# Attention of a hybrid encoder block in two passes: maxima of the queries first, then scores with keys on partitions

## Chip, cores, metric

One Trainium2 chip, all 8 cores, one program in 8 copies. Each core computes 208 rows of the output and shares nothing with the others. The metric is device time in microseconds of the slowest core. TensorE, VectorE, ScalarE, GpSimd and SyncE are PE, DVE, ACT, POOL and SP in the profile. Engines wait for one another only by semaphores, which the code sets by hand.

## The reference

One layer of an encoder with two branches: attention with 8 query heads on 2 key heads (this change is in it), and an mLSTM. Both are projected, gated and merged, and a gated MLP follows. The attention, cut to what matters:

```python
q = rmsnorm(q.reshape(B, S, 8, 64), q_norm); k = rmsnorm(k.reshape(B, S, 2, 64), k_norm)
q = apply_rope(q, cos, sin); k = apply_rope(k, cos, sin)
q = q.reshape(B, S, 2, 4, 64).transpose(0, 2, 3, 1, 4) * 64 ** -0.5
s = jnp.einsum('bkgqd,bksd->bkgqs', qblk, k)
p = jax.nn.softmax(s, axis=-1)
o = jnp.einsum('bkgqs,bksd->bkgqd', p, v)
```

S is 512 for one request (3 cores) and 1024 for the other (5 cores). All data are float32.

## The kernel before

A core has 208 queries (`OWN`), in two halves of 104 (`QT`), and up to 1024 keys in 8 tiles of 128 (`NCT`). Products are made in fp32r on numbers split in two: a high part (ScalarE's copy rounds it) and a low part (VectorE subtracts the high part from the number). A product of two such numbers takes three matmuls (`mm3`, L200, lines L202 to L204), or two where high and low columns stand side by side (`mm3_wide`, L207: a product of 416 columns, L210, and one of 208, L211). A weight comes by DMA as a chunk of 128x1024 into one of 3 raw buffers; `high` (L728) makes its high part on ScalarE, `lower` (L1165) its low part on VectorE, each in a ring of 4. A ring place comes free when the product four chunks earlier is done.

The program is a fixed list on each engine. Around the attention it is:

- Keys are normed and turned (VectorE the even columns, GpSimd the odd, `rotate_even` L1188, `rotate_odd` L595), written twice side by side, transposed on TensorE (`turn_keys`, L1782) and split. Then the same for queries, where ScalarE writes the second copy (`repeat_queries`, L822). `k_stack` holds the keys' high part twice, on partitions 0 to 63 and 64 to 127, `q_stack` the queries' high and low part; `k_low` holds the keys' low part and, on partition 64, a mask of the keys, `q_main` the queries' high part and a row of ones. So two matmuls give one bank of masked scores. Queries carry a factor below zero: scores stand negated, and the greatest is a minimum.
- The attention loop (TensorE L1922 to L1937) runs over 16 units u = (head, half of the queries). `scores(u)`: 4 matmuls of 512 columns, queries on partitions. VectorE takes the minimum of 1024 columns (`least`, L1372), ScalarE the exponential with the minimum as bias and the sum of the row (`exponential`, L924). TensorE transposes the 104x1024 probabilities in two halves of four (`turn_probs`, L1897), ScalarE and VectorE split them out of PSUM (`keep_probs`, L931 and L1378), and `weigh` (L1906) multiplies them with the values, 8 pairs of 128 and 64 columns a unit. VectorE divides by the sum (`combine`, L1384: a reciprocal of one column and two operations on 64).
- Between these stands filling work: nine projections (`mo` 0 to 3 and `ga` 0 to 4), each a job of 8 units of `mm3_wide` (`attention_fill`, L130). Before a job starts, its predecessor must have been copied out of the one bank that all nine use (`unit`, L1810). With each finished job VectorE and ScalarE do `keep_job` and the high and low part of the chunk four places on.
- VectorE also has the scans of the mLSTM's gates in this loop, one of eight parts (`gate_scans`, L1410) behind each of the units 3 to 10.
- Behind the loop come the jobs `mk` 0 and 1, whose weight chunks `mkv` 0 to 3 are prepared by the loop's last jobs; the fourth takes the ring place of `ga` 4. Then the transposes of gate rows (L1944) and of the attention's output (L1953), and the mLSTM.

## Time and profile before

| what | us |
|---|---|
| median of 3 runs | 562.04 |
| lowest and highest | 560.36, 565.06 |
| profiled execution, core 3, first to last instruction | 559.3 |
| the other cores in it | 549.0 to 558.5 |
| TensorE busy | 508.6 (91%) |
| VectorE busy | 402.6 (72%) |
| ScalarE busy | 301.2 (54%) |
| GpSimd busy | 85.5 (15%) |

The span is that of the slowest core in one execution, the profiled one; all durations below are from it. It lies below the times of all three runs, which hold what comes ahead of the first instruction and behind the last as well. Shares are means over stages of different kinds. In a timeline of TensorE one matmul starts before the end of the one before it, so its cost in a sequence is the distance between starts and not the duration shown. The granted clock is 1.00 at 2.4 GHz and 0.50 at 1.2 GHz.

### The profile page before, as it was taken

To read this page: it belongs to the slowest core of one execution; us is meant where nothing else is said; L and a number is where in the kernel's file an instruction comes from. 1 tells how busy PE (TensorE), PEld (TensorE's weight loads), DVE (VectorE), ACT (ScalarE), POOL (GpSimd) and SP (SyncE) were. 2 spreads that over 40 slices of the span, in tenths; PEclk is the share of its full clock that TensorE was granted. 3 is DMA by queue.
4 is the path that set the end of the run, shared out by engine and by line. 5 is a ranking of instruction groups with operands and counts; after the bars stand their busy time and mean duration, and the time that the engine had idled before them with its cause. 6 is when DMAs were issued, how large, how long until landed. Compare 5 with 4: busy or idle time off the path is not lost.

```text
span 559.3 us, 8467 instructions; the slowest of 8 cores (549.0 to 559.3 us)
## 1 busy us (share of the span) xinstructions
PE 508.6 (91%) x3138; PEld 455.3 (81%) x3138; DVE 402.6 (72%) x706; ACT 301.2 (54%) x544; POOL 85.5 (15%) x101
## 2 busy tenths in 40 slices
PE   4679688988899999999999998877999999999994
PEld 4578586877899988898889896757988899888893
DVE  5983898789877342557588883777978777787774
ACT  6746547774455332544275463555666555656552
POOL 2753891000110400013201110001000000000000
PEclk9869877998789999999999999897999999999998
DMA  7551252411131100400034379653567676667731
GB/s 200 171 171 55 86 167 69 136 51 39 64 112 63 52 0 1 128 24 2 1 117 116 127 210 244 209 193 110 189 223 224 205 212 214 199 201 213 225 114 62
DMA packets 22472, 72.69 MB, mean 130 GB/s; under 512 B 3759, under 2 KB 4023, under 8 KB 22432
## 3 DMA queue, kind: packets, MB, share of 16 engines
q1 hardware_dynamic: 21568, 69.17, 40.1%
q0 software_dynamic: 864, 2.99, 2.0%
q8 instruction: 25, 0.41, 0.3%
q14 instruction: 15, 0.12, 0.1%
HBM read 71.29 MB, written 0.86 MB: 129 GB/s over the span
## 4 chain that ended last, share of the span: by engine, by line
PE 67%; DVE 14%; DMA 5%; POOL 5%; ACT 4%; issue 3%; SPq 0%; DVEq 0%; POOLq 0%; ACTq 0%
PE ps L210 16%; PE ps L202 12%; PE ps L204 12%; PE ps L203 12%; PE ps L211 8%; DMA w_raw<-in_weights 3%; DVE w_lo L1170 3%; DMA x_in_t<-in_x_t 2%; PE ps L1902 2%; PE ps L1913 2%; DVE own_x L1178 1%; DVE h L1174 1%; ACT w_hi L734 1%; DVE att_low L1375 1%; PE ps L2002 1%
## 5 line engine op out<-in xcount | busy, mean ns | idle before, releaser
L1170 DVE TENSOR_TENSOR w_lo<-w_raw,w_hi 128x1024 fp32r<-128x1024 f32 (+3 forms) x125 | 148.5, 1190 | 54.1 <-ACT w_hi L734 53.9
L210 PE MATMUL ps<-h,w_hi 128*128 128x416 f32 x512 | 163.8, 378 | 6.7 <-DVE w_lo L1170 2.9
L734 ACT ACTIVATE w_hi<-w_raw 128x1024 fp32r<-128x1024 f32 (+3 forms) x125 | 127.5, 1023 | 52.7 <-DMA w_raw<-in_weights 29.9
L211 PE MATMUL ps<-h,w_lo 128*128 128x208 f32 x512 | 135.3, 264 | 0.0
L210 PEld LDWEIGHTS ps<-h,w_hi 128*128 128x128 f32 x512 | 99.8, 195 | 11.6 <-issue 5.3
L211 PEld LDWEIGHTS ps<-h,w_lo 128*128 128x128 f32 x512 | 101.3, 198 | 1.4
L202 PE MATMUL ps<-w_hi,h 128*128 128x512 f32 (+3 forms) x208 | 75.7, 364 | 15.8 <-DVE h L1174 8.5
L204 PE MATMUL ps<-w_lo,h 128*128 128x512 f32 (+3 forms) x208 | 74.6, 359 | 0.0
L203 PE MATMUL ps<-w_hi,h 128*128 128x512 f32 (+3 forms) x208 | 74.6, 359 | 0.0
L202 PEld LDWEIGHTS ps<-w_hi,h 128*128 128x128 f32 (+1 forms) x208 | 41.8, 201 | 21.7 <-issue 13.2
L204 PEld LDWEIGHTS ps<-w_lo,h 128*128 128x128 f32 (+1 forms) x208 | 41.7, 201 | 5.4
L203 PEld LDWEIGHTS ps<-w_hi,h 128*128 128x128 f32 (+1 forms) x208 | 41.8, 201 | 4.7
L720 POOL TENSOR_TENSOR tail_rs<-tail_ms,minus_half 104x1 f32<-104x1 f32 x6 | 4.2, 699 | 209.0 <-DVE tail_ms L1619 209.0
L204 PE MATMUL ps<-w_lo,ff_hi 128*104 128x512 f32 x88 | 34.6, 394 | 0.0
L202 PE MATMUL ps<-w_hi,ff_hi 128*104 128x512 f32 x88 | 34.6, 394 | 0.0
L203 PE MATMUL ps<-w_hi,ff_lo 128*104 128x512 f32 x88 | 34.5, 392 | 0.0
L935 ACT ACTIVATE pT_hi<-ps 128x416 fp32r<-128x416 f32 x32 | 16.3, 516 | 28.1 <-PE ps L1915 27.8
L1300 DVE SCALAR_TENSOR_TENSOR far_k<-ps,k_scale,far_k 128x256 fp32r<-128x256 f32 x12 | 5.8, 483 | 31.3 <-ACT far_v L870 31.3
L1913 PE MATMUL ps<-v_both,pT_hi 128*104 128x128 f32 x128 | 28.0, 295 | 0.0
L1915 PE MATMUL ps<-v_both,pT_lo 128*104 128x64 f32 x128 | 25.9, 232 | 0.0
L1902 PE MATMUL ps<-ident,probs 104*128 104x104 f32 x128 | 19.5, 281 | 5.2 <-DVE pT_lo L1381 2.7
L1913 PEld LDWEIGHTS ps<-v_both,pT_hi 128*104 128x104 f32 x128 | 23.1, 181 | 0.0
(262 smaller groups left out, 1017.8 us busy)
## 6 DMA issues: line engine op xcount, KB each, us to landing
w_raw<-in_weights SPq DMA_DIRECT2D x114, 512.0 KB, 4.2
x_in_t<-in_x_t SPq DMA_DIRECT2D x7, 512.0 KB, 6.0
w_raw<-in_weights SPq DMA_DIRECT2D x8, 256.0 KB, 3.5
negA<-negA_scratch POOLq DMA_DIRECT2D x1, 832.0 KB, 5.1
x_own<-in_x_rows POOLq DMA_DIRECT2D x1, 832.0 KB, 11.3
out_y<-y_n SPq DMA_DIRECT2D x4, 208.0 KB
w_raw<-in_weights SPq DMA_DIRECT2D x2, 408.0 KB, 8.5
x_in_t<-in_x_t SPq DMA_DIRECT2D x2, 256.0 KB, 3.5
```

Of the source, the lines that this page charges most:

```text
L202: pe.matmul(out, w_hi, x_hi, start=first, stop=False, skip_group_check=True)
L203: pe.matmul(out, w_lo, x_hi, start=False, stop=False, skip_group_check=True)
L204: return pe.matmul(out, w_hi, x_lo, start=False, stop=last, skip_group_check=True)
L210: pe.matmul(out, w_hi, x, start=first, stop=False, skip_group_check=True)
L211: return pe.matmul(out[:, 0, :], w_lo, x[:, 0, :], start=False, stop=last, skip_group_check=True)
L734: act.activation(w_hi[:, c % RING, 0:width(c)], raw[:, c % RAW, 0:width(c)], ACT.Copy).then_inc(w_hi_done, 1)
L935: act.activation(pT_hi[:, half, :], ps[:, 4 + half, 0:4 * QT], ACT.Copy).then_inc(p_hi_done, 1)
L1170: dve.tensor_tensor(w_lo[:, c % RING, 0:n], raw[:, c % RAW, 0:n], w_hi[:, c % RING, 0:n].bitcast(F32), ALU.subtract).then_inc(w_split, 1)
L1300: dve.scalar_tensor_tensor(out=far_k[:, part % 2, 1, :, :], in0=src[:, 0:2 * MD].rearrange("p (h d) -> p h d", h=2), scalar=k_scale[:, par ...
L1902: last = pe.transpose(ps[:, 4 + half, i * QT:(i + 1) * QT], probs[0:QT, u % 2, cols(4 * half + i)], ident[0:QT, 0:QT])
L1913: pe.matmul(ps[0:QT, 6, 0:P], pT_hi[:, half, q], v_both[:, t, g, :], start=t == 0, stop=False, skip_group_check=True)
L1915: last = pe.matmul(ps[0:QT, 6, 0:HEAD], pT_lo[:, half, q], v_both[:, t, g, 0:HEAD], start=False, stop=t == NCT - 1, skip_group_check=True)
```

## The change

The attention no longer runs over heads and halves of queries but over two groups of four heads (one key head each), in two passes. The 832 queries of a group (4 heads of 208) are taken side by side.

- First pass, queries on partitions: 7 blocks of up to 128 queries (`BLOCKS`). `scores(g, c)` makes 4 matmuls of 512 columns, `least` the minima, and `place` puts them on the diagonal of a 128x128 square (`diag`). `turn_max(g)` multiplies a square of ones with the seven squares, by which each partition gets the row of 832 minima; ScalarE copies that row's partition 96 into row 96 of `q_main` (`keep_max`). Row 96 of `k_low` holds -1.
- Second pass, keys on partitions: for each key tile i of 16 (2 groups of 8) `key_scores(i)` makes 4 matmuls of 416 columns; the minimum is subtracted by row 96 of the second product. ScalarE takes the exponential of 128x832 and copies the high part, VectorE makes the low part, both in SBUF. `weigh(i)` makes 6 matmuls of 416 columns with values stationary; beside the high part of the values stand 64 columns of ones (`v_hi_ones`), so that the sums of probabilities appear on partitions 64 to 127. Nothing is transposed, the output neither: it comes out with its features on partitions.
- `combine(g)` divides for a whole group at once: twice a reciprocal of 64x416 out of PSUM and a product of 64x416. The first weighing of the second group waits for it.
- The first pass of the second group runs inside the second pass of the first, a block a step.
- Filling: two units with each of the eight slots of the first pass, none in tiles 0 to 6, six a tile from tile 7 on and eight in the last. The jobs alternate between two banks.
- ScalarE makes the high parts of `mo` 1 to 3 and the three operations of `gate_log` ahead of the first pass. VectorE's `gate_scans` stand behind tiles 3 to 10.
- `k_stack` and `q_stack` now hold a high and a low part each, `k_low` and `q_main` high parts and the rows. Keys and queries are written once, transposed two heads at a time, and copied in more pieces. The constant rows are set by four memsets on GpSimd at its start.

The diff, cut:

```diff
-    ends = [KD + KD // 2 * u for u in range(2 * NQ - 1)] + [len(all_units)]
-    return all_units[ends[u - 1] if u else 0:ends[u]]
+    ends = [0] + [2 * (s + 1) for s in range(NBLOCK + 1)] + [2 * KD + 6 * (s + 1) for s in range(FILLED - 1)] + [len(all_units)]
+    return all_units[ends[slot]:ends[slot + 1]]
...
+            pool.memset(q_m[:, :, :].bitcast(F32), 1.0).then_inc(rows_set, 1)
+            pool.memset(v_hi[:, :, :, HEAD:2 * HEAD].bitcast(F32), 1.0).then_inc(rows_set, 1)
+            step.mark(pool.memset(k_m[:, :, :].bitcast(F32), 0.0))
+            step.wait()
+            pool.memset(k_m[MAX_ROW:MAX_ROW + 1, :, :].bitcast(F32), -1.0).then_inc(rows_set, 1)
...
+            def keep_max(g):
+                act.wait_ge(max_turned, g + 1)
+                act.activation(q_m[MAX_ROW:MAX_ROW + 1, GROUP * g:GROUP * (g + 1), :].rearrange("p h q -> p (h q)"),
+                               row_banks[MAX_ROW:MAX_ROW + 1, 0:GROUP * OWN], ACT.Copy).then_inc(max_kept, 1)
+
+            def exponential(i):
+                b = i % 2
+                act.wait_ge(k_scored, i + 1)
+
+                after(act, weighed, i - 1)
+                act.activation(probs[:, b, :, :], ps[:, 2 * b:2 * b + 2, 0:PAIR * OWN], ACT.Exp, scale=-1.0).then_inc(exped, 1)
...
+            def combine(g):
+
+                dve.wait_ge(weighed, NCT * (g + 1))
+                for e in range(2):
+                    after(dve, o_done, 2 * g + e)
+                    step.mark(dve.reciprocal(o_inv[0:HEAD, :], ps[HEAD:P, 6 + e, 0:PAIR * OWN]))
+                    step.wait()
+                    dve.tensor_tensor(o_all[HEAD * e:HEAD * (e + 1), 1 - g, :], ps[0:HEAD, 6 + e, 0:PAIR * OWN], o_inv[0:HEAD, :],
+                                      ALU.mult).then_inc(o_done, 1)
...
+            for i in range(2 * NCT):
+                keep_probs(i)
+                if i + 1 < NBLOCK:
+                    least(1, i + 1)
+                    place(1, i + 1)
+                if i < 2:
+                    lower(CHUNK["mo", i] + RING)
+                if i == NCT - 1:
+                    combine(0)
+                if NCT - 5 <= i < NCT + 3:
+                    gate_scans(i - NCT + 5)
+                if i > FIRST_FILLED:
+                    for j in attention_jobs(NBLOCK + i - FIRST_FILLED):
+                        keep_job(j)
+                        lower(CHUNK[JOBS[j][:2]] + RING)
+            combine(1)
+            for j in attention_jobs(NBLOCK + FILLED):
                 keep_job(j)
                 lower(CHUNK[JOBS[j][:2]] + RING)
...
-                    done = j if JOB["mo", 0, 0] <= j < JOB["mk", 0, 0] else 0 if j == JOB["mk", 0, 0] else j - 1
+                    done = 0 if j == JOB["mk", 0, 0] else j - 1
...
+            def key_scores(i):
+
+                g, t = divmod(i, NCT)
+                pe.wait_ge(max_kept, g + 1)
+                after(pe, exped, i - 1)
+                for k, q, rows, first in ((k_st, q_st, P, True), (k_m, q_m, MAX_ROW + 1, False)):
+                    for e in range(2):
+                        last = pe.matmul(ps[:, 2 * (i % 2) + e, 0:PAIR * OWN].rearrange("p (h q) -> p h q", q=OWN),
+                                         k[0:rows, g, cols(t)], q[0:rows, GROUP * g + e:GROUP * (g + 1):2, :],
+                                         start=first, stop=not first)
+                last.then_inc(k_scored, 1)
+
+            def weigh(i):
+
+                g, t = divmod(i, NCT)
+                if t == 0:
+                    after(pe, o_done, 2 * g)
+                pe.wait_ge(p_hi_done, i + 1)
...
+                pe.wait_ge(p_split, i + 1)
...
+            for c in range(NBLOCK):
+                scores(0, c)
+                fill(c)
+            turn_max(0)
+            fill(NBLOCK)
+            scores(1, 0)
+            key_scores(0)
+            key_scores(1)
+            pe.wait_ge(job_lo, MH + 2)
+            for i in range(2 * NCT):
+                if i + 1 < NBLOCK:
+                    scores(1, i + 1)
+                elif i + 1 == NBLOCK:
+                    turn_max(1)
+                weigh(i)
+                if i + 2 < 2 * NCT:
+                    key_scores(i + 2)
+                if i >= FIRST_FILLED:
+                    fill(NBLOCK + 1 + i - FIRST_FILLED)
```

TensorE, one unit of the loop before. The rows name what is written and read, and the output's shape.

```order
L1902 MATMUL ps<-ident,probs 128x104 x4
L1913 MATMUL ps<-v_both,pT_hi 104x128
L1915 MATMUL ps<-v_both,pT_lo 104x64
...
L1893 MATMUL ps<-k_stack,q_stack 104x512
L1894 MATMUL ps<-k_low,q_main 104x512
...
L210 MATMUL ps<-h,w_hi 128x416
L211 MATMUL ps<-h,w_lo 128x208
```

And one step of the loop now, on tile 5 of the first group with the last block of the second group ahead of it (L1955, L1956: `scores`; L1986 to L1993: `weigh`; L1974: `key_scores`; L1963: `turn_max` for the next step).

```order
L1955 MATMUL ps<-k_stack,q_stack 64x512
L1956 MATMUL ps<-k_low,q_main 64x512
...
L1986 MATMUL ps<-p_hi,v_hi_ones 128x416 x2
L1989 MATMUL ps<-p_hi,v_lo 64x416 x2
L1993 MATMUL ps<-p_lo,v_hi_ones 128x416 x2
L1974 MATMUL ps<-q_stack,k_stack 128x416 x2
L1974 MATMUL ps<-q_main,k_low 128x416 x2
L1963 MATMUL ps<-max_diag,ones_row 128x128 x6
L1963 MATMUL ps<-max_diag,ones_row 128x64
```

The transposes are gone, the short products of the weighing have become six of 416 columns, and no filling stands in this step.

VectorE before, between the minimum of one unit and that of the next (L1414 and L1399 are scans' parts).

```order
L1375 TENSOR_REDUCE att_low<-ps 104x1
L1170 TENSOR_TENSOR w_lo<-w_raw,w_hi 128x1024
L1414 SCALAR_TENSOR_TENSOR gate_f<-gate_f,scan_max 64x1024
L1388 RECIPROCAL att_inv<-att_sum 104x1
L1390 TENSOR_SCALAR att_half<-ps,att_inv 104x64
L1392 SCALAR_TENSOR_TENSOR att_out<-ps,att_inv,att_half 104x64
L1381 TENSOR_TENSOR pT_lo<-ps,pT_hi 128x416 x2
```

VectorE now, from the last tile of the first group (the first row) to the second tile of the second group (the last).

```order
L1426 TENSOR_TENSOR p_lo<-probs,p_hi 128x832
L1434 RECIPROCAL att_inv<-ps 64x416
L1436 TENSOR_TENSOR att_out<-ps,att_inv 64x416
L1434 RECIPROCAL att_inv<-ps 64x416
L1436 TENSOR_TENSOR att_out<-ps,att_inv 64x416
L1443 SCALAR_TENSOR_TENSOR scan_max<-scan_reset,gate_i 32x816
L1447 SCALAR_TENSOR_TENSOR scan_max<-scan_reset,scan_max,gate_i 32x208
L1426 TENSOR_TENSOR p_lo<-probs,p_hi 128x832
L1451 SCALAR_TENSOR_TENSOR scan_max<-scan_reset,gate_i 32x1024
L1426 TENSOR_TENSOR p_lo<-probs,p_hi 128x832
```

The division has moved from every unit to the end of a group, and stands there in one piece with a scan behind it, ahead of the next low part.

VectorE now, at the end of the stage, up to the low part of the weight for the job behind it.

```order
L1434 RECIPROCAL att_inv<-ps 64x416
L1436 TENSOR_TENSOR att_out<-ps,att_inv 64x416
L1331 TENSOR_TENSOR sig_a<-ps,sig_a 128x208
L1203 TENSOR_TENSOR w_lo<-w_raw,w_hi 128x1024
L1333 TENSOR_TENSOR mk_lo<-ps,mk_hi 128x256 x2
```

Ahead of the last gate copy and the last low part there now stand two such reciprocals and products.

## Rows read from the trace of the kernel before

**Rows 1.** Stretches: us; busy PE, PEld, DVE, ACT, POOL; clock, DMA share, GB/s.

```profile
89.30:100.00 10.70, 9.85 (x34) 8.05 (x35) 6.74 (x7) 8.27 (x13) 0.00 (x0) 0.52 0.28 98
100.00:134.00 34.00, 29.45 (x243) 26.50 (x242) 30.95 (x50) 22.31 (x36) 0.00 (x0) 1.00 0.23 78
134.00:137.60 3.60, 3.60 (x15) 3.04 (x14) 3.53 (x8) 2.56 (x4) 0.00 (x0) 0.53 0.00 0
...
147.80:157.90 10.10, 10.10 (x49) 9.49 (x47) 6.91 (x13) 2.48 (x5) 1.09 (x2) 0.50 0.14 53
...
182.90:300.00 117.10, 116.93 (x713) 103.23 (x714) 63.63 (x153) 48.37 (x124) 16.81 (x26) 1.00 0.16 50
```

**Rows 2.** Timeline of TensorE at full clock: start, duration, line, operation, count.

```profile
139.96 0.46 PE L1893 MATMUL ps<-k_stack,q_stack 128*104 128x512 f32 x1
...
140.95 0.35 PE L210 MATMUL ps<-h,w_hi 128*128 128x416 f32 x1
...
141.24 0.36 PE L210 MATMUL ps<-h,w_hi 128*128 128x416 f32 x1
...
143.64 0.57 PE L1902 MATMUL ps<-ident,probs 104*128 104x104 f32 x4
143.99 0.29 PE L1913 MATMUL ps<-v_both,pT_hi 128*104 128x128 f32 x1
...
144.18 0.29 PE L1913 MATMUL ps<-v_both,pT_hi 128*104 128x128 f32 x1
```

**Rows 3.** The same at half clock, and the wait ahead of a job.

```profile
98.84 0.59 PE L210 MATMUL ps<-h,w_hi 128*128 128x416 f32 x1
...
99.40 0.63 PE L1893 MATMUL ps<-k_stack,q_stack 128*104 128x512 f32 x1
99.83 0.46 PE L1894 MATMUL ps<-k_low,q_main 65*104 65x512 f32 x1
...
147.13 0.43 PE L210 MATMUL ps<-h,w_hi 128*128 128x416 f32 x1 [1.23 <-issue]
```

**Rows 4.** The chain of waits from 127 to 142 us: start, us, what.

```profile
128.20 2.28 DVE scan_sum L1407
...
132.31 1.13 DVE att_low L1375
...
137.69 1.13 DVE w_lo L1170
138.81 1.77 DVE scan_max L1399
...
140.61 0.64 DVE scan_max L1403
```

**Rows 5.** The chain of waits from 60 to 80 us.

```profile
75.13 2.76 POOL k_r L604 x2
```

**Rows 6.** ScalarE by line and shape from 89.3 to 182.9, and line 748.

```profile
L928 ACT ACTIVATE probs<-ps,att_low 104x1024 f32<-104x1024 f32 x16 | 17.8, 1110 | 1.2 <-DVE att_low L1375 1.2
...
L850 ACT ACTIVATE sig_a<-ps 128x208 f32<-128x208 f32 x5 | 1.7, 345 | 3.8 <-PE ps L211 3.8
...
L748 ACT ACTIVATE q_main<-ones x1: 1585/1585/1585, 2.0 to 2.0; 1x1664 fp32r<-1x1664 f32 x1
```

**Rows 7.** Lines 1388 and 1507, ns min/median/max; the last row is core 7's.

```profile
L1388 DVE RECIPROCAL att_inv<-att_sum x16: 125/158/165, 103.4 to 180.7; 104x1 f32<-104x1 f32 x16
L1507 DVE RECIPROCAL m_den<-m_den x8: 166/166/167, 245.9 to 316.2; 104x2 f32<-104x2 f32 x8
L1388 DVE RECIPROCAL att_inv<-att_sum x16: 141/164/165, 100.2 to 173.1; 104x1 f32<-104x1 f32 x16
```

**Rows 8.** Timeline of TensorE at the end of the attention.

```profile
180.46 0.36 PE L202 MATMUL ps<-h,w_hi 128*128 128x256 f32 x1
...
182.93 0.39 PE L202 MATMUL ps<-h,w_hi 128*128 128x256 f32 x1
...
183.74 0.28 PE L202 MATMUL ps<-h,w_hi 128*128 128x256 f32 x1
```

More of the change, by code:

```diff
@@ L36 @@
 GROUP = NQ // NKV
+PAIR = GROUP // 2
+BLOCKS = [(c, min(P, GROUP * OWN - c)) for c in range(0, GROUP * OWN, P)]
+NBLOCK = len(BLOCKS)
+MASK_ROW, MAX_ROW = 64, 96
 MH, MD = 4, 128
@@ L254, in encoder_block @@
     q_ss, q_ms, q_rs = (fx.take(f"q_{n}", [P, 2, NQ]) for n in ("ss", "ms", "rs"))
-    low, p_sum, p_inv = (fx.take(f"att_{n}", [P, 2 * NQ]) for n in ("low", "sum", "inv"))
+    low = fx.take("att_low", [P, NKV, NBLOCK])
     den = fx.take("m_den", [P, 3, 4])
@@ L1880, in _, with scores @@
             turn_queries(1)
-            def scores(u):
-                h, t = divmod(u, 2)
-                g = h // GROUP
-                if u < 2:
-                    pe.wait_ge(q_split, u + 1)
-                    pe.wait_ge(q_repeated_hi, u + 1)
-                after(pe, exped, u - 1)
+            def scores(g, c):
+                n, (start, size) = NBLOCK * g + c, BLOCKS[c]
+                both, high = (q[:, GROUP * g:GROUP * (g + 1), :].rearrange("p h q -> p (h q)")[:, start:start + size] for q in (q_st, q_m))
+                if g:
+                    pe.wait_ge(max_kept, 1)
+                    pe.wait_ge(placed, n)
+                else:
+                    after(pe, placed, n - 2)
@@ L1890, in scores @@
                 for half in range(2):
                     k = slice(half * BANK, (half + 1) * BANK)
-                    out = ps[0:QT, 2 * (u % 2) + half, :]
-                    pe.matmul(out, q_st[:, h, own(t)], k_st[:, g, k], start=True, stop=False)
-                    last = pe.matmul(out, q_m[0:HEAD + 1, h, own(t)], k_m[0:HEAD + 1, g, k], start=False, stop=True)
+                    out = ps[0:size, block_bank(g, c) + half, :]
+                    pe.matmul(out, both, k_st[:, g, k], start=True, stop=False)
@@ L1895, in scores @@
+                    last = pe.matmul(out, high[0:MASK_ROW + 1, :], k_m[0:MASK_ROW + 1, g, k], start=False, stop=True)
                 last.then_inc(scored, 1)
-            def turn_probs(u, half):
-                pe.wait_ge(exped, u + 1)
-                after(pe, p_split, 2 * (u - 1) + half + 1)
-                for i in range(4):
-                    last = pe.transpose(ps[:, 4 + half, i * QT:(i + 1) * QT], probs[0:QT, u % 2, cols(4 * half + i)],
-                                        ident[0:QT, 0:QT])
-                last.then_inc(p_turned, 1)
@@ L1906, in weigh, with turn_max @@
[L1906 to L1915 removed]
+            def turn_max(g):
+                pe.wait_ge(placed, NBLOCK * (g + 1))
+                for c, (start, size) in enumerate(BLOCKS):
+                    last = pe.matmul(row_banks[:, start:start + size], ones_row[0:size, :], diag[0:size, c, 0:size],
+                                     start=True, stop=True)
+                last.then_inc(max_turned, 1)
@@ L1923, in _ @@
[L1923 to L1937 removed]
+            for c in range(NBLOCK):
+                scores(0, c)
+                fill(c)
@@ L1950, in _ @@
             last.then_inc(g_turned, 1)
-            for t in range(2):
-                for n in range(MH):
-                    last = pe.transpose(ps[:, 4 + t, n * QT:(n + 1) * QT], o_all[0:QT, t, cols(n)], ident[0:QT, 0:QT])
-            last.then_inc(a_turned, 1)
             def sum_states(p, t):
```

295 lines of the change are left out of this document (146 added, 149 removed).

## Prediction

> **What bounds the kernel now.** The share of busy time says TensorE, but it is an average, so I went first to the table of stretches for the part that is rewritten: from the first score product at 89.3 us to the end of the last weighing at 180.5, some 91 us of a span of 559.3 [rows 1]. The reader is to see two things there. The granted clock is 0.52 in the first 10.7 us and 0.50 again in 147.8 to 157.9, so TensorE ran at 1.2 GHz and not 2.4. And between 100 and 134 us VectorE is busy 31.0 of 34.0 us and TensorE 29.5. Behind the stage, from 182.9 to 300, TensorE is busy 116.9 of 117.1 us at full clock: what the stage gives back or loses reaches the end undiminished.
>
> Next the timeline of TensorE, by the distance between starts. At full clock four score products take 0.99 us together (139.96 to 140.95), a unit of filling work 0.29 to 0.30, four transposes of probabilities 0.35 (143.64 to 143.99), and one pair of the weighing 0.18 to 0.19 [rows 2]. At half clock a unit takes 0.56 and a product of 512 columns 0.43 [rows 3]. So the stage's work at full clock is 64 products of 0.24 (15.2), 32 groups of transposes of 0.35 (11.2), 128 pairs of 0.18 (23.0) and 72 units of 0.30 (21.6): 71 us of 91. Some 10 us of the rest are half clock (23 us of it on three stretches, less the waits inside them), and 10 are waits. In the timeline TensorE stood 1.23 us ahead of a new job at 147.13, since each job of the filling waits for the copy of the one before out of the same bank; the clock fell right after [rows 1, 3].
>
> Last the chain of waits, which runs through VectorE from 128 to 142 us: the scans of the gates, the minimum, the low parts, all in one queue. Their steps there are the durations for the sums below: minimum of 1024 columns 1.13, low part of a weight 1.13, scan 2.28, scan in two pieces 1.77 and 0.64 [rows 4].
>
> **The change on TensorE.** Scores for the maxima: 14 blocks of four products, 56 of 0.24 instead of 64 (13.4). Scores with keys on partitions: 64 products of 416 columns. The wide product of a unit has 416 columns and takes two thirds of its 0.30, so 0.20 each: 12.8. Weighing: 96 products of 416 columns, 19.2. Spreading the maxima over the partitions: 14 short products at about the 0.12 of a pair's longer half, 1.7. Sum 47.1 against 49.4, with 21.6 of filling on both sides. That is only 2.3 us, so the result hangs on who waits for whom, which has to be walked through.
>
> **Up to the first score.** The keys' rotated rows are written once and not twice. Of `k_r L604 x2`, 2.76 us on GpSimd in the chain of waits, half goes [rows 5], and as much of the same step in the first batch; ScalarE's repeated rows of queries go too. But the first scores now wait for both halves of the queries and not for the first alone, and ScalarE copies each half in three pieces. I let most of the 2 us be eaten by this and start the scores at 88.9, 0.4 us earlier. The four memsets added on GpSimd (about 6,800 elements a partition) lie where it otherwise waits for its first square of x. If they hold up VectorE's first operations the cost is 0 to 1 us; I take 0.
>
> **First pass.** A block is four products and two units: 0.96 + 0.60 = 1.55 at full clock, 1.72 + 1.12 = 2.84 at half. VectorE needs 1.13 + 0.25 for minimum and diagonal, so TensorE sets the pace. With the clock low until 99.9, as before, 11.0 us hold 3.9 blocks and the other 3.1 take 4.8: the last product ends near 104.1. Then, with nothing to hide it: minimum and diagonal 1.4, seven short products 0.85, two units 0.6, ScalarE's copy of the finished job 0.35 [rows 6], and the maximum's row. That is one partition of 832 elements; 1,664 took 1.59 us [rows 6], so 0.85. It stands at 108.3.
>
> **First group of heads.** Scores of block 0 and of the first key tile 1.75 (ScalarE loads its table beside them), exponential 0.9 (1.11 for 1024 columns, [rows 6]), high part 0.85: 111.8. From here VectorE's queue is the longer one for seven steps: seven low parts of 832 columns at 0.93, six minima at 1.16, six diagonals at 0.25, two low parts of weights 2.26, and four gate operations 1.13 + 2.41 + 2.28 + 1.13. Sum 24.1, and 0.5 of waiting: 136.4. TensorE needs 2.96 a step and is covered, while its clock is full.
>
> **Division and second group.** The low part of tile 7 and the weighing's tail: 137.8. Now VectorE takes two reciprocals of 64x416 out of PSUM and two products (0.5 each and a wait), and the first weighing of the second group waits for both; behind it in TensorE's queue stand the scores of tile 10 and all the filling. No reciprocal of more than two columns is in the trace. Bounds: the reciprocal of one column has a median of 158 ns, that of two 166 [rows 7], hence 8 ns a column at the upper end, 3.5 us each; VectorE's other work passes a column in 1.1 ns (1.13 us for 1024), 0.55 us each. On another core the one-column median is 164 [rows 7], which leaves 2 to 3 ns. I take 3, so R = 1.4 us, nearest to the rows that waited alike. Both divisions then cost 2 x (1.4 + 0.6) = 4.0: 141.8. Behind it come a scan (2.41) and the low part of tile 8 (0.93): 145.2; tail, scores of tile 10 and six units: 148.2. From there TensorE leads at 3.75 a step (six products 1.2, four 0.8, six units 1.8). Six steps make 22.5, 170.7; step 15 weighs until 171.8 and fills until 174.2.
>
> **Handover.** Before, the job behind the stage began at 180.46, its last two units, for which the low part of one weight came last, at 182.93, and the job after it 0.8 later, at 183.7 [rows 8]. That low part now stands behind the second division: 171.8 + 4.0, a gate copy 0.3 (ScalarE's of the same size took 0.35, [rows 6]), 1.13: 177.3. The job's first six units end at 176.3, so it waits 1.0 and ends at 178.1. Gain 5.6, and the eight transposes of the output behind it go (0.7 by the 0.35 for four): 6.3. The jobs alternate between two banks; this is in the 3.75 and needs no term of its own. GpSimd's transfer of the gates' maxima now waits for the second spreading too; that is done in step 6 and the scans in step 10, so it costs nothing.
>
> **The clock.** I charged one low stretch. Before, there were two more, 13.7 us long [rows 1]. TensorE now waits about 1 us a step for VectorE and nearly 5 in front of tile 8 (its work ends near 140.4, the low part comes at 145.2). A stretch of 10 us in steps of 2.96 that become 5.4 costs 3.6, and at TensorE's own pace 5. I charge 2.5, between none and one. 6.3 - 2.5 = 3.8: a span of 555.5 for 559.3. The median of the runs shown is 562.04, 2.7 above the span; I forecast 558.0.
>
> **A rule against it.** The rows above allow 1.1 to 8 ns a column for the reciprocal. The Trainium skill, "VectorE: DVE Perf Modes", in the section on what each lane has physically, says that Reciprocal is an iterative divide with a repeat count of 8, not the one pass of an ordinary operation. If that were eight passes a column, an estimate by its clock of 0.96 GHz ("Trainium Kernel Development and Optimization", hardware hierarchy) is 3.5 us each. The medians of 158 and 166 ns on the profiled core agree with it; the 164 of the other core does not.
>
> **Rivals.**
> 1. The slow reciprocal, 8 ns a column, slower. Each microsecond of R costs 2 in front of the second group and 2 at the handover. R = 3.5 makes a division 8.2: the second group starts 4.2 later, and the handover's low part comes at 185.7, so the job ends at 186.4 instead of 183.7. With 0.7 for the transposes that is 2.0 lost; TensorE idles over 5 us in front of tile 8, and the low clock behind it costs 5 more: 562.0 + 7 = 569. The gain of 3.8 is gone at R = 2.35. For it speaks 158 to 166; against it 164 to 166.
> 2. The fast reciprocal and a full clock behind the first stretch. R = 0.55 saves 1.7 at the first division and 0.6 of the handover (then ScalarE's copy of the weight sets it), and the 2.5 for the clock stay away: 553.4.
> 3. The low clock stays for most of the first group, as TensorE waits in every step. Two stretches instead of the half that I charge: 6 more, 564, within 1%.
> 4. The change doesn't do what it says: the filling moves late and the weights with it. A job is 8 units, and a weight has three steps of 3.75 us to arrive; too much room to count.
>
> **How the numbers follow.** This kernel's measurement tells about 1% from no change: 556.4 to 567.7. The forecast has 0.40, and 0.3 of that lies under 556.4; rival 1 0.25, nearly all above 567.7; rival 2 0.24, faster; rival 3 and the rest 0.11, within. Faster 0.36, same 0.41, slower 0.23. The range goes to the rivals on both sides, 551 to 570; the forecast's own is 554 to 562.
>
> **What would show it.** Right: a reciprocal of 64x416 near 1.4 us; VectorE busy over nine tenths from 112 to 136 us while TensorE waits for its low parts; the second group in steps of 3.75; the job behind the stage waiting about 1 us for a weight's low part. Wrong: a reciprocal near 0.55 or 3.5; products of 416 columns that take more than 0.20 at full clock; the first score later than 89.3; a granted clock of 0.5 on more than 20 us after 89.

## The result and the profile after

The changed kernel takes 576.6 us (573.8 to 577.7, 4 runs) where the kernel before takes 562.4 (4 runs): a ratio of 1.0258, interval 1.0208 to 1.0309. That is 2.6% slower, and above the upper end of the range. In the profiled execution the slowest core is core 5, with a span of 575.9 us; the mean span over the eight cores went from 554.9 to 570.7. Times are medians of all runs of a kernel; ratios and their intervals leave out runs in which one half of the chip's cores was slower at a lower clock.

To see where the 16 us came in, I cut each core's span at instructions that both kernels have: the first product of x's sums of squares, the first score, the last weighing, the gates' second transposes, the first weighing of the mLSTM, the transposes ahead of the MLP, the end. Medians over the eight cores of each profiled execution, in us:

| stretch | before | after |
|---|---|---|
| start to sums of squares | 44.6 | 44.1 |
| to first score | 45.1 | 46.2 |
| to last weighing (attention) | 86.0 | 90.7 |
| to the gates' transposes (handover) | 6.9 | 16.5 |
| to first mLSTM weighing | 54.8 | 54.3 |
| to transposes ahead of the MLP | 136.9 | 138.3 |
| to the end | 181.0 | 180.8 |

Two stretches hold most of it. Of the handover's 9.6 us some 2.4 are filling, eight units that now stand behind the last weighing. Next the table of stretches of core 5, which answers to [rows 1]:

```profile
90.00:96.00 6.00, 2.99 (x9) 2.07 (x10) 4.20 (x8) 5.86 (x8) 0.00 (x0) 0.50 0.00 0
96.00:100.00 4.00, 4.00 (x13) 3.55 (x14) 2.55 (x3) 1.13 (x2) 0.00 (x0) 0.50 0.46 131
...
108.00:118.00 10.00, 6.86 (x22) 5.79 (x23) 5.86 (x9) 2.94 (x4) 0.00 (x0) 0.61 0.23 63
118.00:140.00 22.00, 20.11 (x86) 15.26 (x85) 19.75 (x22) 13.56 (x16) 0.00 (x0) 0.94 0.22 67
140.00:148.00 8.00, 7.76 (x26) 6.06 (x25) 5.74 (x6) 4.27 (x5) 0.00 (x0) 0.57 0.00 0
...
152.00:166.00 14.00, 9.23 (x31) 8.06 (x32) 12.34 (x11) 2.94 (x4) 0.00 (x0) 0.63 0.04 8
166.00:192.00 26.00, 26.00 (x161) 24.60 (x159) 16.45 (x19) 16.82 (x23) 3.69 (x7) 1.00 0.46 151
192.00:196.00 4.00, 0.16 (x2) 0.00 (x0) 3.90 (x4) 0.00 (x0) 0.00 (x0) 0.95 0.01 2
196.00:202.00 6.00, 4.60 (x21) 4.60 (x22) 1.77 (x3) 0.38 (x1) 2.48 (x5) 0.50 0.28 87
```

The reader is to see the stretch 192 to 196: TensorE works 0.16 of 4 us while VectorE works 3.90. The clock is low in more places than behind the divisions: at 108 to 118, where the first pass turns into the second, and on this core and core 2 at 140 to 148 too, ahead of the first division. From the first score to the gates' transposes the median core has 30 us at half clock; in the kernel before it had 14. What VectorE does at the two divisions, its timeline says (core 5; start, duration, line, operation, idle time before it and its releaser):

```profile
148.22 2.76 DVE L1434 RECIPROCAL att_inv<-ps 64x416 f32<-64x416 f32 x1 [2.38 <-PE ps L1993]
151.01 0.58 DVE L1436 TENSOR_TENSOR att_out<-ps,att_inv 64x416 f32<-64x416 f32 x1
151.62 2.76 DVE L1434 RECIPROCAL att_inv<-ps 64x416 f32<-64x416 f32 x1
154.42 0.58 DVE L1436 TENSOR_TENSOR att_out<-ps,att_inv 64x416 f32<-64x416 f32 x1
155.04 1.84 DVE L1443 TENSOR_TENSOR_SCAN scan_max<-scan_reset,gate_i 32x816 f32<-32x816 f32 x1
...
189.02 2.76 DVE L1434 RECIPROCAL att_inv<-ps 64x416 f32<-64x416 f32 x1
...
192.43 2.76 DVE L1434 RECIPROCAL att_inv<-ps 64x416 f32<-64x416 f32 x1
...
196.13 1.22 DVE L1203 TENSOR_TENSOR w_lo<-w_raw,w_hi 128x1024 fp32r<-128x1024 f32 x1
```

And TensorE's, the three waits that answer to these, the last being the place of [rows 8]:

```profile
155.06 1.06 PE L1986 MATMUL ps<-p_hi,v_hi_ones 128*128 128x416 f32 x2 [4.33 <-DVE att_out L1436]
...
158.53 1.06 PE L1993 MATMUL ps<-p_lo,v_hi_ones 128*128 128x416 f32 x2 [1.71 <-DVE p_lo L1426]
...
197.40 0.58 PE L208 MATMUL ps<-h,w_hi 128*128 128x256 f32 x1 [5.23 <-DVE w_lo L1203]
```

A reciprocal of 64x416 takes 2.76 us. The forecast rested on 1.4. The tile that starts the second group waits 4.33 us for both divisions and 1.71 more for its low part, which stands behind a scan; the job behind the stage waits 5.23 for a weight's low part. Behind these waits the granted clock is down: 0.63 over 152 to 166, 0.50 over 196 to 202.

### The profile page after: what moved, and what is told of

It reads as the page before. It is cut to its first block, busy times and chain, and to the rows that moved or that the text cites. A ratio compares the mean times of both kernels' runs of the same rounds, so it can differ in the third digit from the quotient of the medians.

```text
span 575.9 us, 7858 instructions; the slowest of 8 cores (566.4 to 575.9 us)
## 1 busy us (share of the span) xinstructions
PE 510.1 (89%) x2896; PEld 451.9 (78%) x2896; DVE 406.5 (71%) x666; ACT 296.3 (51%) x518; POOL 89.8 (16%) x103
## 4 chain that ended last, share of the span: by engine, by line
PE 60%; DVE 20%; DMA 9%; ACT 5%; issue 3%; POOL 2%; SPq 0%; DVEq 0%; POOLq 0%; ACTq 0%
PE ps L216 15%; PE ps L208 11%; PE ps L210 10%; PE ps L209 10%; PE ps L217 7%; DMA w_raw<-in_weights 6%; DVE w_lo L1203 4%; DMA x_in_t<-in_x_t 3%; ACT w_hi L765 2%; DVE att_inv L1434 2%; DVE att_low L1412 2%; PE ps L1974 2%; DVE h L1207 1%; DVE p_lo L1426 1%; PE ps L2086 1%
## 5 line engine op out<-in xcount | busy, mean ns | idle before, releaser
L216 PE MATMUL ps<-h,w_hi 128*128 128x416 f32 x512 | 161.9, 375 | 1.7 <-issue 0.7
L216 PEld LDWEIGHTS ps<-h,w_hi 128*128 128x128 f32 x512 | 98.9, 193 | 5.6 <-issue 2.7
L208 PE MATMUL ps<-w_hi,h 128*128 128x512 f32 (+3 forms) x208 | 76.8, 369 | 18.1 <-DVE h L1207 9.9
L209 PE MATMUL ps<-w_hi,h 128*128 128x512 f32 (+3 forms) x208 | 75.4, 362 | 0.0
L208 PEld LDWEIGHTS ps<-w_hi,h 128*128 128x128 f32 (+1 forms) x208 | 42.8, 206 | 23.9 <-issue 15.0
L209 PEld LDWEIGHTS ps<-w_hi,h 128*128 128x128 f32 (+1 forms) x208 | 42.8, 206 | 4.7
L208 PE MATMUL ps<-h,w_hi 128*128 128x208 f32 (+1 forms) x64 | 20.4, 319 | 8.5 <-DVE w_lo L1203 8.5
L208 PEld LDWEIGHTS ps<-h,w_hi 128*128 128x128 f32 x64 | 14.5, 226 | 9.0 <-DVE w_lo L1203 5.4
L1175 ACT ACTIVATE ff_gate_b<-ps 128x208 f32<-128x208 f32 x22 | 7.5, 342 | 26.7 <-PE ps L217 26.7
L892 ACT ACTIVATE far_k<-ps,k_scale 128x256 fp32r<-128x256 f32 x12 | 5.7, 472 | 29.5 <-PE ps L210 29.5
L1207 DVE SCALAR_TENSOR_TENSOR h<-x_in_t,mix_gain,h 128x1024 fp32r<-128x1024 f32 (+1 forms) x9 | 14.7, 1638 | 8.3 <-ACT h L769 8.3
```

The lines of the kernel that those rows point to most:

```text
L208: pe.matmul(out, w_hi, x_hi, start=first, stop=False, skip_group_check=True)
L209: pe.matmul(out, w_lo, x_hi, start=False, stop=False, skip_group_check=True)
L216: pe.matmul(out, w_hi, x, start=first, stop=False, skip_group_check=True)
L1175: act.activation(gate_b[:, f % 2, :], both_halves(4 + 2 * (f % 2))[:, 1, :], ACT.Copy).then_inc(gate_copied, 1)
L1207: dve.scalar_tensor_tensor(out=h_lo[:, kt, mine], in0=x_in_t[:, kt % XRING, mine], scalar=mix_gain[:, kt:kt + 1], in1=h_hi[:, kt, mine].bi ...
```

## The experiments

My theory: the reciprocals, on TensorE's path at two places. The rivals: the clock and the turnover from pass to pass; the order of VectorE's queue at the end; VectorE's whole queue in the first group. "Attention" and "handover" are the stretches of the table above. The kernel before gave 561.0 to 562.6 us beside these runs.

| run | time, us | ratio to before | attention | handover |
|---|---|---|---|---|
| after | 576.6 | 1.0258 (1.0208 to 1.0309) | 90.7 | 16.5 |
| no_division | 564.5 | 1.0041 (1.0008 to 1.0074) | 86.0 | 10.1 |
| lower_first | 578.5 | 1.0301 (1.0233 to 1.0368) | 90.7 | 18.5 |
| scans_late | 570.7 | 1.0156 (1.0108 to 1.0203) | 85.8 | 16.5 |
| turnover_alone | 574.6 | 1.0228 (1.0165 to 1.0292) | 89.4 | 16.4 |
| fill_wait | 578.5 | 1.0309 (1.0256 to 1.0363) | 92.3 | 16.4 |
| packed | 565.2 | 1.0038 (1.0001 to 1.0075) | 82.6 | 13.3 |
| packed_end | 561.9 | 1.0008 (0.9984 to 1.0031) | 82.5 | 10.1 |
| thrice | 573.9 | 1.0214 (1.0153 to 1.0274) | 88.8 | 10.1 |
| balanced | 560.4 | 0.9971 (0.9935 to 1.0006) | 81.3 | 10.1 |
| turnover | 559.4 | 0.9972 (0.9946 to 0.9998) | 79.0 | 10.1 |
| q_order | 559.9 | 0.9984 (0.9952 to 1.0015) | 81.3 | 10.1 |

**no_division.** Everything stays but the operation of the four reciprocals: a copy stands in each one's place, and the division is left out.

```diff
-step.mark(dve.reciprocal(o_inv[0:HEAD, :], ps[HEAD:P, 6 + e, 0:PAIR * OWN]))
+step.mark(dve.tensor_copy(o_inv[0:HEAD, :], ps[HEAD:P, 6 + e, 0:PAIR * OWN]))
```

> The four reciprocals of 64x416 become copies of the same shape; the division by the sums of probabilities is left out. Reciprocal theory (2.76 us each, twice two of them in series ahead of the product that waits): a copy of such a shape takes about 0.6, so each place loses 4.3 us of queue, and the clock does not fall behind it: 8.5 to 12 us under the changed kernel, 565 to 568 us; the reciprocals hide the whole miss. Rival, the clock and the turnover from pass to pass (first scores to the first group's end took 51 to 54 us where 48.9 were forecast): the reciprocals give 4 us or less, 572 or more. Rival, the late split of the weights at the end of attention: the wait of TensorE there goes from 5.2 to about 1 us, as the split comes 4.3 us earlier.

Measured 564.5, 12.2 us less, where the whole loss against the kernel before was 14.3. The copy takes 0.59 us (core 3, VectorE's timeline, then TensorE's waits behind the first division's place and at the handover, and a stretch):

```profile
143.81 0.59 DVE L1434 COPY att_inv<-ps 64x416 f32<-64x416 f32 x1 [0.74 <-PE ps L1993]
```

```profile
149.79 1.06 PE L1993 MATMUL ps<-p_lo,v_hi_ones 128*128 128x416 f32 x2 [2.45 <-DVE p_lo L1426]
...
184.32 0.39 PE L208 MATMUL ps<-h,w_hi 128*128 128x256 f32 x1 [0.90 <-DVE w_lo L1203]
```

```profile
150.00:154.00 4.00, 4.00 (x13) 3.85 (x14) 3.51 (x4) 0.64 (x2) 0.00 (x0) 0.50 0.02 4
```

Four times 2.17 us are 8.7; each of them was worth 1.4. The wait at the handover fell from 5.2 to 0.9 us, as expected. One part of the expectation missed: the clock still falls behind the first division, as TensorE waits 2.45 us for the low part behind the scan. Attention gave 4.7 us, about the 4.3 that the two reciprocals lost; the handover 6.4 for the same 4.3, and its half clock (0.50 in 196 to 202 above) is gone on all eight cores. The run shows a second thing: with operations of 0.59 us in place of the reciprocals the kernel is still not faster than the one before (1.0041).

**lower_first.** In VectorE's queue the second division goes behind the last gate job and the weight's low part.

```diff
-            combine(1)
             for j in attention_jobs(NBLOCK + FILLED):
                 keep_job(j)
                 lower(CHUNK[JOBS[j][:2]] + RING)
+            combine(1)
```

> The last gate chunk's product and the low half of the next weights are moved ahead of the second group's division on VectorE; nothing is left out. Theory (handover): the low half ends at about 192.6 instead of 197.3 of the profiled run, TensorE's wait of 5.2 us shrinks to under 1, and the low clock behind it goes: 4.5 to 6.5 us under the changed kernel, 570 to 572 us. Rival: what comes behind needs the division itself or a scratch trip, so the wait only moves; under 2 us, 575 or more.

The rival was right: the wait only moved, and became longer (core 3; a stretch and TensorE's timeline):

```profile
192.00:196.00 4.00, 0.92 (x4) 0.95 (x5) 3.21 (x3) 0.00 (x0) 1.25 (x3) 0.50 0.00 0
```

```profile
195.08 0.55 PE L208 MATMUL ps<-h,w_hi 128*128 128x256 f32 x1 [6.04 <-DVE att_out L1436]
```

The second job behind the stage writes the bank from which VectorE still divides (`unit` waits there for `o_done`). Two waits stood one behind the other, the weight's and the bank's, and both were made by the same reciprocals.

**packed and packed_end.** ScalarE copies sums and outputs out of the two banks, one half of the heads beside the other on 128 partitions; TensorE waits for these copies alone, and VectorE divides once a group from SBUF, for the first group behind tile 9. In packed_end the second division goes behind the next job on VectorE, the weight's low part ahead of it, and the second job waits for the copies. The diff is that of packed, cut:

```diff
+for e in range(2):
+    act.activation(o_inv[HEAD * e:HEAD * (e + 1), :], ps[HEAD:P, 6 + e, 0:PAIR * OWN], ACT.Copy).then_inc(o_kept, 1)
+    act.activation(o_all[HEAD * e:HEAD * (e + 1), 1 - g, :], ps[0:HEAD, 6 + e, 0:PAIR * OWN], ACT.Copy).then_inc(o_kept, 1)
...
+dve.wait_ge(o_kept, 4 * (g + 1))
+step.mark(dve.reciprocal(o_inv[:, :], o_inv[:, :]))
+step.wait()
+dve.tensor_tensor(o_all[:, 1 - g, :], o_all[:, 1 - g, :], o_inv[:, :], ALU.mult).then_inc(o_done, 2)
```

> ScalarE copies each group's sums and outputs out of the banks, both halves side by side on 128 partitions; VectorE then divides once per group (128x416) from SBUF, for the first group two tiles later. Nothing is left out. If a reciprocal goes by columns and not by partitions, each takes 2.76 us again, two instead of four, and the wait of TensorE ahead of the ninth tile (4.3 us, then 1.7, then a low clock) goes: first place 5 to 8 us, second place about 2 (ScalarE's copies stand ahead of the next weights' high half, 1.7 us): 567 to 570 us. Rival, reciprocal by elements: 5.5 us each, the second place as before and the first hidden: 570 to 573. Rival, low clock of other origin: the clock stays at half speed behind the first group and less than 4 us comes back, 573 or more.

> To the version with the division from SBUF: the second group's division also moves behind the next job on VectorE, the low half of the next weights goes ahead of it, and the second job after attention waits for the four copies of the banks instead of for the division; nothing is left out. Theory (at the end of attention two waits stand one behind the other, weights first and bank second, so that taking away either alone gave nothing): the stretch from the last weighing product to the gates' transposes goes from 12 to 13.4 us to 9 to 10.5, and 2.5 to 4 us come back: 561 to 563 where the version with the division from SBUF has 565.2. Rival: something third stands behind them (the copies themselves, ScalarE's queue): the stretch keeps 12 or more and the time 564 or more.

packed gave 11.4 us of the 14.3 lost, more than expected. One reciprocal on twice the partitions costs the same, and the wait ahead of tile 8 is 0.16 (core 3):

```profile
147.25 2.75 DVE L1442 RECIPROCAL att_inv<-att_inv 128x416 f32<-128x416 f32 x1
```

```profile
144.04 0.64 PE L1993 MATMUL ps<-p_hi,v_hi_ones 128*128 128x416 f32 x2 [0.16 <-ACT att_out L969]
```

packed_end met its numbers: the handover is 10.1 in every core, as without a division, and the kernel is level with the one before. So the step that did nothing alone (lower_first) gives 3.2 us in the handover once the bank is free; the whole kernel's gain, 565.2 to 561.9, is near that, but the two ratios' intervals overlap.

**pieces and thrice.** The price itself. pieces cuts each group's first reciprocal into 104, 208 and 104 columns; thrice takes each reciprocal of packed_end three times over, which gives the same value.

> The first reciprocal of each group is cut into pieces of 104, 208 and 104 columns, the second stays 64x416; nothing is left out. If the price goes by columns at 6.6 ns each: about 0.7, 1.4, 0.7 and 2.76 us, plus 0.06 to 0.1 us of fixed cost a piece. Rival, a price with a large fixed part (2.76 us of which 1 us or more is fixed): the pieces take 1.4 us or more each for 104 columns. The whole kernel's time stays within 1 us of the changed kernel's.

> To the version with the division from SBUF and the end of attention mended (561.9 us): each group's reciprocal of 128x416 is taken three times over, 5.5 us more of VectorE in each group; nothing is left out. Theory (in this version the division has left TensorE's path; VectorE has 1 to 1.5 us of slack a tile in the second group): the first place costs 0 to 3 us, the second, between two jobs, delays the second job's low half and costs 2 to 5 us: 564 to 570. Rival, every us of a reciprocal costs what it did in the changed kernel (12.2 us for 4 x 2.18 us, 1.4 us a us): 15 us, 577.

pieces took 576.4 us in its one run, as the changed kernel. Its rows (core 5):

```profile
L1435 DVE RECIPROCAL att_inv<-ps 64x416 f32<-64x416 f32 x2 | 5.5, 2759 | 0.1
L1435 DVE RECIPROCAL att_inv<-ps 64x104 f32<-64x104 f32 x4 | 3.1, 774 | 0.8 <-PE ps L1994 0.7
L1435 DVE RECIPROCAL att_inv<-ps 64x208 f32<-64x208 f32 x2 | 2.8, 1390 | 0.0
```

From 104 to 416 columns that is 1985 ns for 312, or 6.4 ns a column, with about 0.1 us fixed (774 less 104 x 6.4). The 774 is a mean of 810 for the piece that waits and 740 for the one that follows at once, so the slope is known to some 0.2 ns. thrice missed the theory's upper end: 573.9, 12.0 us for 11.0 of reciprocals, 6.3 in attention and 5.1 behind the handover. The 2.75 us of one division were covered; VectorE had no room for 5.5 more. On core 3 its third reciprocal of the first group, the copy behind it, and TensorE's wait:

```profile
156.77 2.75 DVE L1446 RECIPROCAL att_inv<-att_inv 128x416 f32<-128x416 f32 x1
...
160.32 0.36 DVE L1341 TENSOR_TENSOR sig_o<-ps,sig_o 128x208 f32<-128x208 f32 x1
```

```profile
160.78 0.69 PE L216 MATMUL ps<-h,w_hi 128*128 128x416 f32 x1 [5.24 <-issue]
```

The profile names no releaser for this wait. That it is VectorE's copy of the job before is read from the code (`unit`) and the times, 160.32 and 160.78.

**scans_late and balanced.** VectorE's gate operations move: in the changed kernel to tiles 8 to 15, in packed_end to tiles 4, 6, 8, 9, 11 to 14, with the division behind tile 10. The diff is that of scans_late:

```diff
-                if NCT - 5 <= i < NCT + 3:
-                    gate_scans(i - NCT + 5)
+                if i >= NCT:
+                    gate_scans(i - NCT)
```

> The eight gate scans and products of VectorE are moved from tiles 3 to 10 to tiles 8 to 15; nothing is left out. Theory (VectorE's queue sets the first group's end): 7.0 us of five of them go from the first group, where TensorE then becomes the bound (busy 10.2 of 12 us there): 2 to 4 us under the changed kernel, 572 to 575. Rival: TensorE's half clock bounds the stretch in front of the division, and the scans delay the second group's tiles instead, whose products are few then: no change or up to 3 us slower, 576 to 580.

> To the version before this one: VectorE's eight gate scans go to tiles 4, 6, 8, 9, 11, 12, 13 and 14 and the first group's division to tile 10; nothing is left out. Theory (VectorE's queue sets the first group's pace; later there is slack): the first group loses 4.5 to 6 us of scans, of which TensorE's own work leaves 2 to 4; first score to last weighing goes from 82.6 to 79 to 81 us: 558 to 561 us. Rival: VectorE's work moved behind the first group delays the second (35 us of it against 30 of TensorE's): 82 to 85 us in that stretch, and 562 to 565.

scans_late gave 6.0 us, more than expected. From the first score to the division it takes 47.9 to 49.8 us where the changed kernel took 51.2 to 54.3, and from there to the last weighing 36.3 to 37.2 for 37.6 to 39.1, since no scan stands any more between the division and the low part for which TensorE waits. So VectorE's queue was the bound in front of the division and behind it. balanced gave only 1.2 us in attention and nothing certain in time: with the division off the path the scans were nearly covered.

**fill_wait.** In the changed kernel, 16 units of projection instead of 6 stand behind the last tile of the first group, ahead of the wait.

```diff
-    ends = ... + [2 * KD + 6 * (s + 1) for s in range(FILLED - 1)] + ...
+    ends = ... + [max(2 * KD + 16, 2 * KD + 6 * (s + 1)) for s in range(FILLED - 1)] + ...
```

> To the changed kernel: 16 units of projection instead of 6 stand behind the last tile of the first group, just ahead of the wait for the division, and none or two behind the next two tiles; nothing is left out, and the reciprocals stay where they are. Theory (a wait of 4.3 us on TensorE and the half clock behind it are most of the price): the wait is covered by 3 us of units moved forward from later tiles and the clock stays up: 4 to 7 us less, 570 to 573. Rival (VectorE is the bound there; the units' ends come on top of its queue behind the division): the tiles behind wait for VectorE instead, under 2 us, 575 or more.

The rival was right. TensorE's waits on core 3, then ScalarE's ahead of the last of them:

```profile
148.99 0.64 PE L1986 MATMUL ps<-p_hi,v_hi_ones 128*128 128x416 f32 x2 [1.32 <-DVE att_out L1436]
152.46 1.06 PE L1993 MATMUL ps<-p_lo,v_hi_ones 128*128 128x416 f32 x2 [2.45 <-DVE p_lo L1426]
159.20 1.06 PE L1986 MATMUL ps<-p_hi,v_hi_ones 128*128 128x416 f32 x2 [4.30 <-ACT p_hi L962]
```

```profile
156.57 0.90 ACT L903 ACTIVATE sig_o<-sig_o 128x832 f32<-128x832 f32 x1 [7.58 <-DVE sig_o L1331]
```

The wait of 4.3 us shrank to 1.3 as planned, and came back at the very next tile with the clock at 0.50 from 152 to 160. That tile's high part stands in ScalarE's queue behind a gate operation, and this one waited 7.58 us for VectorE's copies of the two jobs that had been moved forward. Work for TensorE does not cover a delay of VectorE when each job's end gives VectorE more to do.

**turnover_alone and turnover.** Of the 16 units that fill the first pass, one stands behind each of the first six blocks, five ahead of the product that turns the maxima and five behind it; in the changed kernel, and in balanced.

```diff
-    ends = [0] + [2 * (s + 1) for s in range(NBLOCK + 1)] + ...
+    ends = [0, 1, 2, 3, 4, 5, 6, 11, 16] + ...
```

> To the changed kernel: of the 16 units of projection that fill the first pass, one stands behind each of the first six blocks, five ahead of the product that turns the maxima and five behind it; nothing is left out. Theory (a half clock of some 6 us is a charge for the waits of the turnover): first score to last weighing goes from 90.7 to 87.5 to 89.5 us, 573.5 to 575.5. Rival: VectorE's queue sets the first group, so nothing is won: 576 to 577.

> To the version before this one: of the 16 units of projection that fill the first pass, ten stand at its end, five ahead of the product that turns the maxima into a row and five behind it, and one behind each of the first six blocks; nothing is left out. Theory (TensorE waits 1.5 and 1.3 us there, and the clock is 0.5 for about 6 us behind): the waits are covered and the clock stays up: 2 to 4 us less, 555 to 558 us. Rival: the units delay the maxima themselves, whose row is on the path, and the waits were free: no change or up to 2 us more than the version before this one.

Alone it gave 2.0 us, with overlapping intervals, and 1.3 in attention. On balanced, attention went from 81.3 to 79.0; the time, 559.4, missed the 555 to 558 expected, and that gain is not beyond the measurement. Three stretches that begin 14 us behind the first score, in packed_end (core 3) and in turnover (cores 1 and 4), then TensorE's waits in packed_end and on core 1 of turnover:

```profile
102.90:111.90 9.00, 6.04 (x21) 5.07 (x22) 5.71 (x8) 2.78 (x4) 0.00 (x0) 0.67 0.25 67
```

```profile
105.30:114.30 9.00, 7.02 (x36) 5.88 (x37) 5.34 (x9) 5.26 (x7) 0.00 (x0) 1.00 0.32 101
```

```profile
99.90:108.90 9.00, 7.38 (x27) 6.38 (x28) 4.68 (x7) 2.78 (x4) 0.00 (x0) 0.62 0.22 68
```

```profile
104.54 1.11 PE L1970 MATMUL ps<-max_diag,ones_row 128*128 128x128 f32 x7 [3.22 <-DVE max_diag L1431]
```

```profile
105.37 1.11 PE L1971 MATMUL ps<-max_diag,ones_row 128*128 128x128 f32 x7 [1.68 <-DVE max_diag L1432]
109.48 0.50 PE L1963 MATMUL ps<-k_stack,q_stack 128*128 128x512 f32 x1 [1.32 <-ACT q_main L951]
```

The wait ahead of the maxima's product is 1.4 to 3.8 us on the 24 cores of after, packed_end and balanced, and 0.9 to 1.7 with the new spread; the second wait stays at 1.3. From 14 to 23 us behind the first score the granted clock is 0.60 to 0.68 on all of those 24 cores; with the new spread it is 1.00 on five cores of eight in turnover, four in turnover_alone and two in q_order. In turnover, attention lasts 78.6 to 79.0 us on the five cores that kept the full clock and 80.1 to 81.1 on the three that did not, near balanced's 81.3: so on these cores the gain goes with the clock. The spread makes the full clock possible and not certain, and the slowest core sets the time.

**q_order.** In turnover, ScalarE makes both halves of the queries' high parts before it copies either to the other partitions.

```diff
 keep_queries(0)
 keep_queries(1)
+repeat_queries(0)
+repeat_queries(1)
...
```

> To the version with the projection's units around the turnover: ScalarE makes both halves of the queries' high parts first and their copies on the other partitions after that, so that VectorE's last subtraction no longer waits 0.7 us; nothing is left out. Theory (the first scores wait for the last of these eight operations, 0.9 us later than in the kernel before): TensorE starts its scores 0 to 0.7 us earlier, the whole 558.5 to 559.4 us where the version before this one has 559.4; this is also the version that is measured longest against the kernel before. Rival: ScalarE's last copy then ends last, nothing changes.

The rival was right: the first score comes 46.1 us behind the sums of squares, as in turnover (46.0), and now waits for ScalarE's last copy (core 3):

```profile
87.34 0.76 PE L1967 MATMUL ps<-k_stack,q_stack 128*128 128x512 f32 x1 [3.15 <-ACT q_stack L868]
```

Attention was 81.3 in this profile where turnover had 79.0, with the same order of work there. Six cores instead of three had the clock fall at the turnover; the two others have 79.3.

## Why the prediction was wrong

**The step that failed** is "I take 3, so R = 1.4 us", the size of one term. R is 2.76. That a division stands on TensorE's path at two places was in the sum and in rival 1, and no_division shows that mechanism. The error was in the choice inside the bounds of 0.55 to 3.5. Durations of one and two columns [rows 7] are nearly all fixed cost, and one column alone scatters from 125 to 165 ns; a difference of 2 or 8 ns between their medians could not bound a slope. On five of the eight cores the one-column median is 158 to 160 ns and on three 163 or 164, so the row taken as the nearer was the rarer one. The Trainium skill, "VectorE: DVE Perf Modes", in the section on the fixed hardware budget of a lane, gives Reciprocal a repeat count of 8. The trace agrees with the direction and not with the size of the estimate that I made from it: 6.4 ns a column against 1.1 for the minimum of 1024 columns [rows 4] is nearly six such passes, not eight. The 3.5 us were 0.7 too high, the 1.4 chosen were 1.4 too low.

**The price of R** was also too small. I had 4 us for each microsecond; no_division gives 12.2 for 2.17, 5.6. The rest goes with the half clock at the handover; attention itself gave 4.7 for 4.3. Rival 1's own number, 569, is too low for R = 3.5, since 2.76 gave 576.6. On a straight line between no_division and the changed kernel, R = 1.4 would have given 569 (an estimate), so R explains some 7.6 us of the miss of 18.6. And the sign did not turn at R = 2.35, as rival 1 had it: at 0.59 there was no gain either.

**The starting value** is the second step that failed, and the next in weight, 5.1 us. The forecast took the stage from core 3, where first score to last weighing lasted 91.1 us; the median core has 86.0, and the fastest 83.3. From the first score to the gates' transposes core 3 was at half clock for 24 us, the median core for 14. So 5.1 of the 8 us gained in this stretch were not the change's but that core's, and ten more microseconds at half clock account for about as much (an estimate). On the median core the forecast would have been about 3 us in attention and 3 lost in the handover: no gain at all.

**The walk through the stage** was too short as well. My sum for attention after the change is 82.9 us with two reciprocals of 1.4 in it, and 81.3 with 0.59; no_division measures 86.0. Of these 4.7 us about 3 lie in front of the division (52.0 for 48.9 us behind the first score). That packed measures 82.6 is no support for the 82.9, since it has no division on the path.

**Point by point.** The memsets cost nothing (44.6 to 44.1 up to the sums of squares). First score 0.4 us earlier: wrong, it came 1.0 later. It waits for both halves of the queries, and these stand behind four pieces of k_stack on VectorE (core 5, TensorE's timeline):

```profile
88.71 0.55 PE L1930 MATMUL ps<-ident,q_r 104*128 104x104 f32 x4 [2.44 <-DVE k_stack L1261]
90.15 0.93 PE L1930 MATMUL ps<-ident,q_r 104*128 104x104 f32 x4 [0.89 <-DVE k_stack L1261]
93.94 0.76 PE L1955 MATMUL ps<-k_stack,q_stack 128*128 128x512 f32 x1 [2.87 <-DVE q_stack L1302]
```

Before, the same place waited 0.23 and 1.23 us. Which of the added pieces costs most was not tried one by one; q_order excludes ScalarE's order alone. The maxima's row 19.4 us behind the first score: 19.6 (18.7 and a copy of 0.86), right. The first low part 22.9 behind it: 25.0; the scores of the second group ran at half clock there (0.61 in 108 to 118 above), which was not in this term. The division at 48.9: 51.9 in the median. A product of 416 columns 0.20 at full clock: a pair starts every 0.38, right. Steps of 3.75 in the second group: right (168.17 and 171.88 on core 5):

```profile
168.17 0.56 PE L1986 MATMUL ps<-p_hi,v_hi_ones 128*128 128x416 f32 x2
...
171.88 0.56 PE L1986 MATMUL ps<-p_hi,v_hi_ones 128*128 128x416 f32 x2
```

Second group 34.0 from division to last weighing: 38.7, of which 2.7 are R; the other 2.0 go with the half clock behind the division. Handover, last weighing to the gates' transposes, 6.3 to the end of the first job and 3.6 for the second as before: 9.9. With the real R it was 16.5, and 10.1 with the division away or off the path. There I walked the weight's low part behind the division, and missed that the second job's bank is the division's source: at R = 1.4 it would have cost nothing. The clock, 2.5 us: the low stretch behind the first division stood under rival 1 and came true; those at the turnover and at the handover were not in the forecast. One of the signs of being wrong, a clock of 0.5 on more than 20 us after 89, came true with 30 us on the median core.

The misses add up: 1.4 us up to the first score, 5.1 of starting value, 7.8 in attention (90.7 for 82.9) and 6.6 in the handover, less the 2.5 charged for the clock beside these stretches: 18.4 of the 18.6 between 558.0 and 576.6. Behind the attention, medians of the other stretches differ by up to 1.5 us between runs, so the sum is good to a microsecond or two. In the prediction itself 108.3 should be 108.1 and 558.0 should be 558.2, which changes nothing. Not tried: a run with R at 1.4, and one that moves only the clock.

**What the change is worth.** With the division moved, the two passes are level with the kernel before (packed_end), and the best version measured, turnover, is at 0.9972, 0.3% below it: within what I called no change.

## What to carry to other kernels

A new shape of a costly operation such as a reciprocal needs a row of a like shape; without one, a range of six to one in its price must stay in the chances, and it belongs off the path until it is measured. A result that a busy engine must still work on is first copied out of the bank, by an engine that is idle there, so that the next product waits for a copy. Before a gain is subtracted from a stretch, that stretch is read on all cores: the slowest one may own its length to a low clock that the change doesn't touch.

## What the runs showed of the hardware

- VectorE's reciprocal in float32 goes by columns: 774, 1390 and 2759 ns for 104, 208 and 416 columns. 128 partitions from SBUF take 2.75 us and 64 from PSUM 2.76, so packing two halves side by side halves the cost. The Trainium skill, "VectorE: DVE Perf Modes", in the section on reductions along partitions, says that each of the 128 lanes is a pipeline of its own along the free dimension; these rows agree.
- A copy of the same 64x416 takes 0.59 us, less than a quarter.
- With the same program (turnover), and nearly the same waits of 1.68 and 1.3 us on core 1 and 1.62 and 1.3 on core 4, TensorE's granted clock stayed at 1.00 on the first core and fell to half on the second. Which cores these are differs among the three kernels with the new spread.
